# Moving attention's scores and its products with v from behind a unit of weights to its middle, in a two-block transformer kernel

## What was changed

The scores and the products with v are called from `attention_mid`, with the waits that they had, and `attention_side` is gone from PE. In the middle of a step the order is now, for each set: `qk`, `turn_probs`, `pv`, behind q20, q30, q31 or n1 where there is one; set 1 comes ahead of set 2, and that ahead of set 3. Where a set has only `pv` and the next set has `qk`, they follow one another as before. What ACT, DVE, POOL and SP do, and in which order, is not changed.

```diff
-            def attention_side(a, s, qk_wait, pv_wait):
+            def attention_mid(a, s, qk_wait, pv_wait):
 
                 s = s - A0[a.set]
                 if 0 <= s < len(GROUPS):
                     qk_wait(GROUPS[s][0])
                     qk(a, s)
-                if s in (6, 8) or s == 10 and a.set < 3:
+                if 4 <= s < 4 + len(GROUPS):
+                    turn_probs(a, s - 4)
+                if s in (6, 8, 10):
                     pv_wait(s - 6)
                     pv(a, (s - 6) // 2)
-
-            def attention_mid(a, s):
-
-                s = s - A0[a.set]
-                if 4 <= s < 4 + len(GROUPS):
-                    turn_probs(a, s - 4)
-                if s == 10 and a.set == 3:
-                    pv(a, 2)
...
-                attention_side(attentions[0], s,
-                               lambda tile: pe.wait_ge(side_read, 14 + 2 * tile),
-                               lambda g: pe.wait_ge(side_read, 16))
...
-                attention_mid(attentions[0], s)
+                attention_mid(attentions[0], s,
+                              lambda tile: pe.wait_ge(side_read, 14 + 2 * tile),
+                              lambda g: pe.wait_ge(side_read, 16))
...
-                for a in attentions[1:]:
-                    attention_side(a, s, qk_wait(a), pv_wait(a))
...
                 for a in attentions[1:]:
-                    attention_mid(a, s)
+                    attention_mid(a, s, qk_wait(a), pv_wait(a))
```

## What the kernel has to compute

```python
# first block: 8 heads of 64, a query block of 128 tokens at a time
logits = einsum('bqhd,bkhd->bhqk', qi, k) * scale + (cqi[..., :, None] - cum[..., None, :])
logits = where(key_pos <= q_pos, logits, -inf)
out = einsum('bhqk,bkhd->bqhd', softmax(logits), v)
# second block: a dilated mixture over 8 heads, and a 128-token window with sinks over 16 heads (2 kv heads)
s = einsum('nbqhgd,nbkhd->nbhgqk', qb, kb) * hd ** -0.5
p = exp(where(valid, s, -inf) - m);  o = einsum('nbhgqk,nbkhd->nbqhgd', p, vb) / denom
# both: x = x + mix @ w_out; x = x + mlp(norm(x)); every projection is fp32, x @ w with K = 2048
```

## The kernel as it stood

| what | us |
|---|---|
| median of 3 runs (2451.31 to 2454.28) | 2451.59 |
| span of the profiled execution, first to last instruction | 2449.6 |
| the last matmul of that execution ends | 2445.9 |
| PE busy / DVE busy / ACT busy | 2440.3 / 1797.3 / 1237.2 |

### Profiler output for the unedited kernel

How to read it: one execution, slowest core, us unless ns; L and a number is a source line. 1 busy time by engine, 2 the same in 40 slices (tenths; PEclk the granted TensorE clock), 3 DMA queues, 4 the chain that set the end, 5 groups by cost and what they waited for, 6 DMA issues and landing times.

```text
span 2449.6 us, 28947 instructions
## 1 busy us (share of the span) xinstructions
PE 2440.3 (100%) x11683; PEld 2041.8 (83%) x11683; DVE 1797.3 (73%) x1732; ACT 1237.2 (51%) x1314; POOL 61.2 (2%) x67
## 2 busy tenths in 40 slices
PE   9999999999999999999999999999999999999999
PEld 8888888888888888888888888788888888888887
DVE  5775587777755785876775558886788878887887
ACT  5545544445444444444444457875554444545543
POOL 0410000000000000000000000000300000000000
PEclk9999999999999999999999999999999999999999
DMA  8555466666655565565656556445555565656654
GB/s 256 173 186 177 166 191 201 193 204 194 237 189 188 185 205 189 196 195 184 205 189 190 205 182 194 140 155 167 176 191 198 196 203 182 205 200 194 201 189 155
DMA packets 233907, 467.18 MB, mean 191 GB/s; under 512 B 14192, under 2 KB 25984, under 8 KB 233390
## 3 DMA queue, kind: packets, MB, share of 16 engines
q1 hardware_dynamic: 232222, 460.09, 57.7%
q10 hardware_dynamic: 1552, 5.25, 0.6%
HBM read 463.20 MB, written 2.10 MB: 190 GB/s over the span
## 4 chain that ended last, share of the span: by engine, by line
PE 97%; DVE 2%; issue 0%; ACT 0%; POOL 0%; DMA 0%; ACTq 0%; DVEq 0%; POOLq 0%
PE acc L1723 13%; PE acc L1719 13%; PE acc L1720 13%; PE acc L459 10%; PE acc L450 10%; PE acc L452 10%; PE acc L479 5%; PE acc L485 2%; PE tp L479 2%; PE sd L479 2%; PE acc L1777 2%; PE acc L1774 2%; PE acc L1773 2%; PE tp L485 1%; PE sd L485 1%; PE sd L1774 1%
## 5 line engine op out<-in xcount | busy, mean ns | idle before, releaser
L435 DVE TENSOR_TENSOR wlo<-raw,whi 128x2048 fp32r<-128x2048 f32 (+1 forms) x384 | 870.7, 2269 | 524.6 <-ACT whi L427 523.9
L427 ACT ACTIVATE whi<-raw 128x2048 fp32r<-128x2048 f32 (+1 forms) x384 | 725.1, 1890 | 792.1 <-PE acc L1723 335.3
L1719 PE MATMUL acc<-whi,opA_hi 128*128 128x512 f32 x840 | 327.1, 389 | 0.0
L1720 PE MATMUL acc<-whi,opA_lo 128*128 128x512 f32 x840 | 326.8, 389 | 0.0
L450 PE MATMUL acc<-whi,opA_hi 128*128 128x512 f32 x768 | 304.7, 397 | 0.0
L452 PE MATMUL acc<-whi,opA_lo 128*128 128x512 f32 x768 | 299.4, 390 | 0.0
L1723 PE MATMUL acc<-wlo,opA_hi 128*128 128x512 f32 x840 | 225.1, 389 | 0.1
L1719 PE MATMUL acc<-whi,opB 128*128 128x512 f32 x536 | 209.5, 391 | 0.0
L1720 PE MATMUL acc<-whi,opB 128*128 128x512 f32 x536 | 208.6, 389 | 0.0
L459 PE MATMUL acc<-wlo,opA_hi 128*128 128x512 f32 x768 | 192.6, 392 | 0.2 <-DVE wlo L435 0.2
L1723 PEld LDWEIGHTS acc<-wlo,opA_hi 128*128 128x128 f32 x840 | 157.6, 188 | 33.2 <-DVE wlo L435 0.5
(11 more groups left out here) (421 smaller groups left out, 3626.4 us busy)
## 6 DMA issues: line engine op xcount, KB each, us to landing
raw<-in_w_in SPq DMA_DIRECT2D x66, 1024.0 KB, 5.4
raw<-in_w_mlp_up SPq DMA_DIRECT2D x64, 1024.0 KB, 5.4
raw<-in_w_mlp_down SPq DMA_DIRECT2D x64, 1024.0 KB, 5.0
raw<-in_w_in SPq DMA_DIRECT2D x120, 512.0 KB, 4.7
raw<-in_w_gate SPq DMA_DIRECT2D x88, 512.0 KB, 3.8
raw<-in_w_up SPq DMA_DIRECT2D x88, 512.0 KB, 4.7
raw<-in_w_down SPq DMA_DIRECT2D x88, 512.0 KB, 4.6
raw<-in_w_out SPq DMA_DIRECT2D x32, 1024.0 KB, 5.0
```

The lines of the kernel that those rows point to most:

```text
L427: eng.activation(whi[:, j % SPL, k, 0:cols], raw[:, j, k, 0:cols], ACT.Copy).then_inc(hi_split, share(k))
L435: eng.tensor_tensor(wlo[:, j % SPL, k, 0:cols], raw[:, j, k, 0:cols], whi[:, j % SPL, k, 0:cols].bitcast(F32), ALU.subtract).then_inc(lo_s ...
L1719: pe.matmul(acc[:, b, m, :], hi[:, 2 * v + a, rows], whi[:, s, 2 * a + b, :], start=first and a == 0, stop=False)
L1720: pe.matmul(acc[:, b, m, :], lo[:, 2 * v + a, rows], whi[:, s, 2 * a + b, :], start=False, stop=False)
```

## Forecast, written ahead of the run

PE was taken to bound the kernel, busy 2440.3 of 2449.6 us. To 2451.6 it added +2.4 (+3.1 at unit 26, minus seams of 0.45 and 0.2) and 1.6 for the clock: 2455.6 us, range 2451.8 to 2457.9.

## Measured

Run time stayed within half a per cent, up by 0.18%.

The changed kernel takes 2456.26 us (median of 20 runs, 2455.31 to 2457.82) against 2451.58 us (20 runs beside them, 2451.01 to 2454.28): 1.0018 of the time, interval [1.0012, 1.0024]. It is 4.7 us slower; the forecast was 4.0 us slower. In 19 of the 20 runs the mean granted clock was 0.999; the profiled execution before has 1.000, and so have all 102 runs of the kernel before that stand beside the experiments. The profiled execution has a span of 2454.8 us; a run's time is 1.7 us more than its span.

The account below looks back on a forecast made before the run.

Parts of the forecast that it names:

- The likeliest case: Forecast of 2455.6 us, chance 0.42: PE stalls at unit 25, the clock falls there, and saved seams return a little.
- part 3: At unit 25, the 3.3 us stall drops the clock: 1.6 us taken, half of a bound of 3.3 us.
- position at unit 26, without the clock: Start of unit 26 in set 1's stretch: 1584.7 us against 1581.58 before, +3.1 us.
- seams behind unit 26: Nine seams between weight products and small fp32 work saved behind unit 26: 0.45 us less.
- set 0: First block: four seams saved (at s' = 4, 5, 6, 8), 0.2 us less, with no new wait.
- Part 1, the seams: Fewer separate runs of small fp32 work: 14 seams at 0.05 us, -0.7 us, bounds 0 and -1.4.
- Part 2, unit 20: Middle of unit 20: PE waits 1.6 us for ACT's copies of k1; DVE shifts by about 0.8 us.
- Part 2, unit 25: Middle of unit 25: group 5's scores wait for DVE's read of group 4, leaving PE idle 3.3 us.
- Nothing new behind: Behind unit 25: no new wait between steps 27 and 43; unit 26's scores find the bank free.
- Rival 3: Stall is small: waits cost 1 us or nothing net, seams remain; 2450.9 to 2452.6 us, chance 0.08.
- rival 1: At unit 25 the stall comes but the clock stays: 2451.6 + 2.4 = 2454.0 us, chance 0.32.
- rival 2: At unit 25 the clock falls and stays down as long as in the opening: price 3.3, 2457.3 us, chance 0.18.

## Afterwards

### Why the prediction was right

**The likeliest case came true**, with its sign, its place and its three parts. The places and the waits were worked out; that the total came so near owes something to luck, in the clock's price above all (part 3). The sum of the terms, as predicted and as measured:

| term | predicted | measured |
|---|---|---|
| position at unit 26, without the clock | +3.1 | +3.55 (5.15 - 1.6) |
| clock | +1.6 | +1.6 |
| seams behind unit 26 | -0.45 | -0.68, of which -0.30 in unit 33 |
| set 0 | -0.2 | -0.13 |
| sum | +4.0 | +4.3 |

The spans differ by 5.2 us, that is 4.3 and the opening's 0.85, and the medians by 4.7, within what the opening makes uncertain.

**Part 1, the seams.** The sign was right; the price per seam is not shown unit by unit. From unit 26 to unit 44 the change wins 0.68 us, 0.30 of them in unit 33, where I had counted no seam. The 0.38 us left are 0.04 for each of the nine steps with a seam, if all of it is theirs, and set 0's 0.13 us are 0.03 for each of its four, where I took 0.05. But the nine units themselves add up to nothing (+0.01 us), and the row that I had named for it missed: unit 29 was to be 0.05 us shorter than 6.82 and takes 6.86 (1611.28 to 1618.14). What I overlooked is that part of a seam falls in the next unit. The first product of a unit is followed after 0.31 us where `qk` of 128 columns stood ahead of it (1545.75 to 1546.06 before), and after 0.23 us where low products did (1548.27 to 1548.50 in the change), so a call moved from behind a unit to its middle makes that unit longer and the next one shorter. Set 0 shows it: units 35 to 38, where the scores moved alone, are 0.21 us longer in all and the following ones 0.34 us shorter; unit 45, with only a `pv` moved, is 0.13 us longer and unit 46 as much shorter. Only positions with the same work ahead of them, such as those of units 35 and 47, can be compared that closely.

**Part 2, unit 20.** The wait was to be 1.6 us; the row says 1.42, and the step from unit 20 to its scores is 5.32 us where it was 3.74 to the low products, so 1.58 us are lost. That PE's wait of 1.1 us ahead of unit 25 would vanish came nearly true: 0.36 us remain of it, as ACT is late too (its high part of unit 25 starts at 1572.71, where it was 1571.01 before; 0.98 us later, counted from unit 20).

**Part 2, unit 25.** The wait was to be 3.3 us and is 3.24. The delay of DVE was put at 0.8 us, and its read comes 0.98 us late (1581.44 against 1579.74, less 0.72):

```profile
1581.44 0.69 DVE L2023 TENSOR_TENSOR scores<-sd,win_mask 128x512 f32<-128x512 f32 x1
```

From there to unit 26 I counted 3.4 us; with 14 products in the gap it takes 1584.57 - 1580.98 = 3.59. These two and 0.04 us of latency are the 0.4 us by which the term was too small. The kernel with step 20 put back bears out another sentence, that DVE's read stands at the end of its own work: with PE's delay gone, DVE reads at 1580.53, which counted from unit 20 is before's place (1579.74 + 0.79), and PE waits as long.

**"Nothing new behind"** is true of the change as it stands, since its waits show none. I gave as the reason that step 26's bank would be free; the kernel with steps 20 and 25 put back shows how near that was: there PE, no longer late, waits 1.4 us for it. Nor was step 24 on the prediction's list, whose wait of 0.54 us shows once step 20 is put back. Rival 3, a stall that is small or nothing, falls by the 3.24 us row.

**Part 3, the clock.** The fall in 19 of 20 runs decided for the forecast against rival 1, and rival 1's kernel was in effect built twice, by filling the gap: 2454.18 and 2454.71 us, 2.2 and 2.7 above before, where it said 2.4. Its size, "half of the bound", was a guess between 0 and 3.3 that came out at 1.6 us here, which was luck, and at 2.7 us in the profiled execution with step 20 put back (13.90 - 11.20). Both grounds of it are weaker than they look. In the opening the granted clock stands at 1.00 in the windows of both kernels, so that the low level there is read from the matmuls' rate and not from the clock's record. And the fall after 2.4 idle us at the span's end is that of one execution. All 13 profiled executions end with 3.6 to 3.8 us without a matmul; in six the clock fell after 2.4 to 2.9 us, in two after 3.6 or 3.7 us, and in five not at all, as with the reads of steps 26 and 27 early, whose last matmul ends at 2451.36:

```profile
2451.50:2455.00 3.50, 0.00 (x0) 0.00 (x0) 0.85 (x2) 0.00 (x0) 0.00 (x0) 1.00 0.79 293
```

So a wait of this length made a fall likely, not certain. The low level of 6.8 us with step 20 put back is rival 2's, so rival 2 is a variant of the same fall and not another case. What I didn't foresee is that part of a fall can lie inside the wait, where it costs nothing.

### What to carry to other kernels

To move work ahead of other work on the bounding engine, list for each moved instruction when its releaser ends, not only whether the order is allowed: of 35 moved calls four came ahead of their releaser (steps 20, 24, 25 and 26), two of them hidden by the others' delay, and one made most of the loss; q21's transposes, which stood ahead of it, had been its cover. A stall of a few microseconds on TensorE can cost more than its own length, for the clock; products of no use during half of it were enough to avoid that here. An engine's late read is not mended by putting it first on that engine's list, if what it displaces feeds the engine that feeds it.

### What the hardware showed beyond that

- **Waits and the clock.** It fell behind the wait of 3.2 us in 19 of 20 runs of the change. With 1.9 us as the longest wait of a kernel the mean was 0.999 in 8 of 11 runs (both reads early) and in 5 of 11 (with step 20 put back as well). With longest waits of 1.4 to 1.7 us (step 25 put back; steps 20 and 25 put back; 24, 14 or 7 products; only unit 26's read early) it was 1.000 in all 66. The length of the wait alone does not decide, as the ends of the spans show.
- **The fall is not tied to the wait's end.** It came 1.0 us after PE had resumed in the change, 0.9 and 1.2 us after in the two kernels with both reads early, and while PE idled with step 20 put back. It held 6.8 us in this last one and 3.4 us in the three others.
- **The opening varies.** In the changed kernel's execution the first unit starts at 7.57 us as before, the second at 12.22 against 11.34, and from the third on it is 0.85 us later. The first unit's products, which no edit touches, are 0.43 us apart until about 9.6 us, where before they ran at full rate from 8.0:

```profile
8.15 0.63 PE L452 MATMUL acc<-whi,opA_lo 128*128 128x512 f32 x1
8.57 0.63 PE L450 MATMUL acc<-whi,opA_hi 128*128 128x512 f32 x1
...
9.80 0.40 PE L452 MATMUL acc<-whi,opA_lo 128*128 128x512 f32 x1
10.04 0.40 PE L450 MATMUL acc<-whi,opA_hi 128*128 128x512 f32 x1
```

  From 9.80 on they are 0.24 us apart, and the granted clock is 1.00 in the windows over both stretches. These are 0.85 us of the span which belong to the execution and not to the change, and the reason why positions counted from unit 20 say more than spans do.
